# A hybrid encoder trunk: the recurrence's next forget projection ahead of the transposes, and one tile's weights rounded earlier in a feed-forward layer

**Profile.** How to read it: one execution, slowest core, us unless ns; L and a number is a source line. 1 busy time by engine, 2 the same in 40 slices (tenths; PEclk the granted TensorE clock), 3 DMA queues, 4 the chain that set the end, 5 groups by cost and what they waited for, 6 DMA issues and landing times. The chain is left out here.

```text
span 2889.2 us, 57534 instructions
## 1 busy us (share of the span) xinstructions
PE 2774.8 (96%) x23004; PEld 2681.7 (93%) x23004; DVE 1829.1 (63%) x2764; ACT 943.5 (33%) x1423; POOL 672.5 (23%) x327
## 2 busy tenths in 40 slices
PE   8989999998999999999689999999999999999999
PEld 7879999998888999999678999999999999999987
DVE  6663877415777777789695687741353545787730
ACT  5663222224444322222363222222222222322221
POOL 3112000243233300013533300024334424200033
PEclk9999999999999999999789999999999999999999
DMA  4101222332111222232201232233322222132232
GB/s 139 38 30 59 80 94 87 109 101 75 58 57 58 70 79 88 92 105 75 82 2 38 81 95 93 89 110 97 108 80 95 67 81 74 46 97 91 90 114 80
DMA packets 65700, 231.50 MB, mean 80 GB/s; under 512 B 8192, under 2 KB 8960, under 8 KB 65056
## 3 DMA queue, kind: packets, MB, share of 16 engines
q1 hardware_dynamic: 62928, 222.56, 24.2%
q10 hardware_dynamic: 2640, 7.02, 0.8%
HBM read 227.45 MB, written 2.10 MB: 79 GB/s over the span
## 5 line engine op out<-in xcount | busy, mean ns | idle before, releaser
L247 PE MATMUL ps<-xs,wr 128*128 128x264 f32 x12864 | 1576.9, 284 | 17.2 <-POOL wr L225 9.7
L247 PEld LDWEIGHTS ps<-xs,wr 128*128 128x128 f32 x12864 | 1561.6, 188 | 24.0 <-POOL wr L225 9.7
L225 POOL TENSOR_TENSOR wr<-raw,wr 128x1024 fp32r<-128x1024 f32 x240 | 589.9, 2464 | 2036.9 <-ACT wr L217 2036.3
L247 PE MATMUL ps<-hid,wr 128*128 128x264 f32 x5376 | 659.1, 285 | 8.9 <-POOL wr L225 5.7
L247 PEld LDWEIGHTS ps<-hid,wr 128*128 128x128 f32 x5376 | 655.7, 190 | 10.6 <-POOL wr L225 6.1
L217 ACT ACTIVATE wr<-raw 128x1024 fp32r<-128x1024 f32 x416 | 434.6, 1049 | 345.9 <-PE ps L247 265.1
L475 DVE TENSOR_TENSOR ub<-ps,rstd 128x528 f32<-128x528 f32 x176 | 124.6, 708 | 146.6 <-PE ps L247 146.0
L225 DVE TENSOR_TENSOR wr<-raw,wr 128x1024 fp32r<-128x1024 f32 x176 | 214.3, 1218 | 0.0
L535 ACT ACTIVATE hid<-scr 128x528 f32 x88 | 56.9, 647 | 383.3 <-DVE scr L494 383.3
L532 ACT ACTIVATE scr<-scr 128x528 f32<-128x528 f32 x88 | 57.0, 648 | 366.7 <-DVE scr L490 366.7
L487 DVE SCALAR_TENSOR_TENSOR scr<-ub,convp,scr 128x528 f32<-128x528 f32 x176 | 135.4, 769 | 24.7 <-DVE scr L484 19.8
(11 more groups left out here) (303 smaller groups left out, 2328.5 us busy)
## 6 DMA issues: line engine op xcount, KB each, us to landing
raw<-in_stream SPq DMA_DIRECT2D x416, 512.0 KB, 3.5
work<-in_ret_tab ACTq DMA_DIRECT2D x4, 1056.0 KB, 5.5
h<-in_h SPq DMA_DIRECT2D x8, 264.0 KB, 6.1
out<-h SPq DMA_DIRECT2D x8, 256.0 KB, 4.2
work<-in_s_b ACTq DMA_DIRECT2D x1, 512.0 KB, 3.6
work<-in_s_c ACTq DMA_DIRECT2D x1, 512.0 KB, 4.7
convp<-in_convp ACTq DMA_DIRECT2D x4, 88.0 KB, 2.3
work<-in_mla_tab ACTq DMA_DIRECT2D x1, 264.0 KB, 2.5
```

What stands on the lines that cost most here:

```text
L225: pool.tensor_tensor(wr[:, s, 1].rearrange("p a b -> p (a b)"), raw[:, s, :], wr[:, s, 0].rearrange("p a b -> p (a b)").bitcast(F32), ALU. ...
L247: mm = pe.matmul(out[:, q], wr[:, slot, w, b0 + k], x[k][v][:, q * HALF:(q + 1) * HALF], start=start and k == 0 and p == 0, stop=stop and ...
```

**Old kernel.**

| what | value |
|---|---|
| time, median of 3 runs | 2887.44 us (2886.24 to 2889.31) |
| time of the profiled execution | 2891.06 us |
| its span in the trace | 2889.2 us |
| TensorE matmuls busy | 2774.8 us (96%) |
| VectorE busy | 1829.1 us (63%) |
| ScalarE busy | 943.5 us (33%) |
| GpSimd busy | 672.5 us (23%) |
| one round of the head loop (VK at 915.85, next at 952.04) | 36.2 us |
| a projection of 48 matmuls in it | 6.07 us |
| evacuation of a projection, VectorE L1667 | 0.71 us |
| the three copies of M, VectorE L1723 to L1725 | 0.27, 0.27, 0.15 us |

**Task.**

```python
def gla_chunkwise(q, k, v, log_f, chunk):
    ...
    G = jnp.cumsum(gc, axis=3)
    G_last = G[..., -1:, :]
    q_dec = qc * jnp.exp(G)
    k_inv = kc * jnp.exp(-G)
    k_tail = kc * jnp.exp(G_last - G)
    attn = jnp.where(causal, jnp.einsum("nbhid,nbhjd->nbhij", q_dec, k_inv), 0.0)
    o_intra = jnp.einsum("nbhij,nbhjv->nbhiv", attn, vc)
    def step(state, xs):
        qd, kt, vv, gl = xs
        o_inter = jnp.einsum("bhid,bhdv->bhiv", qd, state)
        state = state * jnp.exp(gl)[:, :, 0, :, None] + jnp.einsum("bhjd,bhjv->bhdv", kt, vv)
        return state, o_inter
    ...

def hgrn2_mixer(a, w_in, lb, g_o, w_o):
    q, f, i_in, g = jnp.split(a @ w_in, 4, axis=-1)
    q = jax.nn.silu(q)
    forget = lb + (1.0 - lb) * jax.nn.sigmoid(f)
    log_f = jnp.log(forget)
    k = 1.0 - forget
    o = gla_chunkwise(q, k, i_in, log_f, HGRN_CHUNK)      # 8 heads of 128
    o = rms_norm(o, g_o) * jax.nn.silu(g)
    return o @ w_o

def conv_glu_ffn(a, w_up, conv_w, conv_b, w_down):
    u = causal_conv_width_3(a @ w_up) + conv_b
    gate, val = jnp.split(u, 2, axis=-1)
    return (jax.nn.silu(gate) * val) @ w_down
```

**Patch.** The forget projection of the next head (`f'`) goes from behind `VK` and `M` to the start of the round, on all engines that walk the list. In the feed-forward layer ahead of a mixer with set-up work, ScalarE rounds the three weight units `rounds(3)` (those of the fifth output tile) ahead of the third tile's square instead of behind it; `rounds(4)` and later ones stay behind the square of the tile before.

```diff
@@ ffn_act
             for m in range(DT):
-                if not setup or m >= 3:
+                if not setup or m >= 4:
                     rounds(m)
-                if setup and m == 1:
-                    rounds(2)
+                if setup and m in (1, 2):
+                    rounds(m + 1)
                 tail_hi_(act, n + 1, m, tile_free, g0 + 1 + 2 * KT + m + 1)
                 tail_square_(act, n + 1, m)
@@ hgrn
-            X_SEQ = ["VK", "M", "f'", "OM", ("S", 0), "e1'", "e2'", "q'", ("S", 1), ("O", 0), ("S", 2), ("O", 1), ("S", 3),
+            X_SEQ = ["f'", "VK", "M", "OM", ("S", 0), "e1'", "e2'", "q'", ("S", 1), ("O", 0), ("S", 2), ("O", 1), ("S", 3),
                      "ri'", ("O", 2), ("O", 3), "sq", "rg'", "e3'", "e4'", "Q", "i'", "e6'", "g'", "N", "F", "e5'"]
```

**Estimate beforehand.** TensorE, busy 96% of the span, was taken to pace the kernel, so only its gaps count. 2887.4 + 17 (steady heads) + 1 (first head) + 0 (feed-forward) = 2905 us, 8 times in 10 between 2897 and 2911.

**Effect.** Slower: a run takes 0.95% more time than it did.

| | before | after |
|---|---|---|
| time, median | 2888.38 us (2886.24 to 2891.63) | 2919.62 us (2918.22 to 2920.41) |
| span of the profiled execution | 2889.2 us | 2918.6 us |

The kernel before was measured again beside the changed one. The medians differ by 31.2 us, where 17 + 1 us had been forecast. The ratio is given as 1.0095, with a 95% interval of 1.0073 to 1.0117, which is 21 to 34 us.

A forecast was written before the change was run, and what follows sets the result against it.

The forecast's parts named there:

- 17 + 1 us: Recurrence: 17 us lost over six steady heads, 2.8 us more TensorE standing in each, plus 1 us in the first head.
- the next head's forget projection no longer hides the copies of the transposes: Recurrence: copies after the transposes, formerly covered by 6.07 us of projection matmuls, leave TensorE standing 3.4 us a head.
- The size of that term: Recurrence: 2.8 us more standing in each of six steady heads, 17 us, and 1 us lost in the first head.
- the feed-forward edit brings nothing: Feed-forward layer: the 4.24 us wait at the fifth tile's weights moves one tile on, so 0 us.

**Why the prediction was wrong.**

The kernel took 2919.6 us, 31.2 us more than before, where 2905 us and at most 2911 us had been forecast. The main cause of the slowdown is that TensorE stands still 3.34 us in each steady round of the recurrence, and that its clock, lowered by that gap, then runs the work behind it slowly. The recurrence grew from 348.8 to 379.8 us, by 31.0 us. With 26 transposes that nothing needs put into the gap of each round, which left the gap's end where it was, it took 364.9 us: 14.8 us of the loss are the clock, and the other 16.2 us are the longer path, with a small rest of slow clock in the first round.

- **That the next head's forget projection no longer hides the copies of the transposes: right.** The forecast path from the projection's end to the first product was evacuation, sigmoid, table load, value copy, key copy and meta copies, with a gap of 3.4 us a round. The trace shows 3.34 us and these operations in this order. With ScalarE's value copy alone put ahead of the sigmoid and the table load the gap was 1.51 us and the kernel 2896.7 us: ScalarE's order made the larger half of the gap.
- **The size of that term: about right.** 17 us were forecast for six steady rounds and 1 us for the first. With the clock kept up by the extra transposes a steady round takes 38.5 us against 36.15 before, so six cost 14 us; the first costs some 2 us, part of it clock. Together that is 16.2 us against 18.
- **The term that failed, because it was missing: TensorE's clock.** The sum priced the gap as idle time and carried the work behind it at its old durations. Behind the gap the same eight products took 2.08 us instead of 1.16, at a granted clock of 0.73 on average over 10.2 us: part at 2.4 GHz, part at 1.2 GHz. That is 14.8 us over the seven rounds, and 18 + 14.8 would have given 2920. The trace of before held the sign: four transposes took 1.11 us after the first round's 8.2 us wait, at a granted clock of 0.50, and 0.61 to 0.66 us in later rounds. The Trainium skill (TensorE: Matmul & The Clock Gate, "Part 1: The HAM clock gate") says that the clock of an idle TensorE is halved and comes back only after it has been busy for a while. The trace agrees, with 0.81 in the seventh round's gap, 0.73 behind it and 1.00 further on.
- **That the feed-forward edit brings nothing: right on the kernel before, and for the reason given.** Its wait for weights went from before the fifth tile (4.24 us) to before the sixth (4.99 us), since the next weights still came behind the fourth tile's square, and VectorE's set-up work for the next mixer held that tile's evacuation at 38.2 us behind the first tile's. With that edit alone the kernel took 2888.6 us against 2890.4, ratio 0.9994 (0.9981 to 1.0006). The rounding that moved forward slowed the set-up operations beside it from 0.42 to 2.5 us, but three others went back to their usual 0.69 us. The Trainium skill (SBUF — State Buffer, "Who interferes with whom") says that a VectorE operation with two SBUF inputs and a GpSimd operation that reads SBUF exclude each other for a whole instruction. These durations agree: an operation then lasts about as long as GpSimd's 2.4 us split.
- **What stays open:** with the recurrence edit alone the kernel took 2930.5 us, 11 us more than with both edits. The recurrence was as long (379.5 us); the S5 mixer with its feed-forward layer, which neither edit touches, took 636.1 us instead of 624.5, with longer waits of TensorE for GpSimd (28.1 us instead of 19.9). The S5 mixer was shorter in every profiled kernel with the feed-forward edit (238.4 to 239.6 us) than in the two without it (242.9 and 251.2 us), so that edit may be worth something behind the other one. One profiled execution of each does not show it, and the cause was not found.

**What to carry to other kernels.**

Price a new gap of TensorE twice: the time it stands, and the work behind it, some of which runs at half clock. Here the second was nearly as large as the first (14.8 and 16.2 us), and the rows for it were in the profile of before, in the same instruction behind a short and a long wait. Before a long projection is moved, list what ran on the other engines in its shadow, and in that of the work behind it: work that cost nothing there (here five copies, a sigmoid and a table load) becomes a chain once the shadow is gone. The order on one engine alone can give most of it back: with ScalarE's value copy put first the kernel took 2896.7 instead of 2919.6 us.

**What the runs showed of the hardware that was not expected.**

- Work that nothing needs can pay: 26 extra transposes a round, in a gap that they did not lengthen, took some 15 us off the kernel, as the granted clock stayed at 1.00 in all rounds but the first.
- A gap of 1.51 us, the same in every steady round once ScalarE took the value copy first, lowered the clock behind it in every second round (0.83 over 10 us) and not in the others (1.00).
- The same 3.34 us gap did not act at once in every round: in the second round the granted clock was still 1.00 in the gap, the first products behind it ran at their full-clock durations (0.39 and 0.46 us, and 1.24 for the eight that take 1.16), and the projection behind them took 7.45 instead of 6.07 us, with 0.82 over the 9.25 us from the first product on.
